# A hybrid decoder layer on eight cores: x handled first, own-row steps and splits reordered, z groups among the last splits, and the whole of w_ada's products on VectorE

### Which function is being tuned?

```python
cond = silu(c)
shift, scale, gate = split(cond @ w_ada + b_ada, 3)            # w_ada is 2048 x 6144
h = layernorm(x) * (1 + scale) + shift
rq, rk, rv, rg, hq, hf, hi, hg = split(h @ w_in, SPLIT_POINTS)  # w_in is 2048 x 7168
ret = rmsnorm(retention(rotary(rq), rotary(rk), rv)) * silu(rg) # 4 heads, keys 128, values 256
hgo = rmsnorm(hgrn2(hq, hf, hi, lower_bounds)) * w * silu(hg)   # 8 heads of 128
z = ALPHA * x + gate * (concat(ret, hgo) @ w_out)               # w_out is 2048 x 2048
out = layernorm(z) * ln_w + ln_b
```

### What was edited?

- `cond` and the bounds are made later: the small inputs are transposed after x tile 5 (`SMALLS_AFTER`), cond is made after x tile 6's normalization and the bounds after the first block of w_ada. TensorE's first wait is for the identity matrix alone, which SyncE now loads ahead of x (it stood first on ScalarE's queue).
- `mod_direct` is gone: VectorE multiplies all four k rows of each w_ada block, and only VectorE frees the buffers.
- Splits: x tiles 0 and 1 are split one step earlier (step 6 of rk 1); at step 7 stand own piece 2 of rg 2, the four pieces of rg 3 that are first used, then piece 3 of rg 2; its pieces 4 to 7 follow in rg 2's step 0. Before, pieces 2, 3, 4, x 0, x 1 and then the four of rg 3 stood at step 7.
- Loads: x tiles 2 and 3 are issued behind rg 2's last piece instead of ahead of its piece 4; the last four pieces of rg 3 go ahead of rg 2's piece 5, not 6.
- TensorE's own-row steps: rg 2 steps 0 to 3, rg 3 steps 0 to 3, rg 2 steps 4 to 7, `ret_sums(1)`, rg 3 steps 4 and 5; before, all of rg 2 and then rg 3, with `ret_sums(1)` in rg 3's step 3.
- `gt_shift`, `gate_diag` and `rot_own` lie in `v_buf`'s memory, and the first `gt_shift` waits for `ret_qk(0)` instead of the rotated queries.
- z groups 0, 1 and 2 (`residual`) stand behind VectorE's turn for the splits of w_out pieces 55, 59 and 63; group 3 stays at the end.

```diff
@@ -42,7 +42,7 @@
-ADA_DVE = 3
+SMALLS_AFTER = 5
...
@@ -120,6 +120,7 @@
+Z_AFTER = [len(OUT_ORDER) - 9 + 4 * nb for nb in range(3)]
...
@@ -146,10 +146,10 @@
-    assert done == rg2[5]
-    at[LAST_K, STEPS - 1] += [("x", G, 0), ("x", G, 1)] + LATE_OWN[:XE_SLOTS]
+    at[LAST_K, STEPS - 2] += [("x", G, 0), ("x", G, 1)]
+    at[LAST_K, STEPS - 1] = [("own", UNIT_NO["rg", 2], 2)] + LATE_OWN[:XE_SLOTS] + [("own", UNIT_NO["rg", 2], 3)]
...
-    at[u, 0] += [("own", u, kp) for kp in range(5, STEPS)]
+    at[u, 0] += [("own", u, kp) for kp in range(4, STEPS)]
...
@@ -175,7 +175,9 @@
-for _step in RING_STEPS + LATE_OWN + [("out", 0, j) for j in range(len(OUT_ORDER))]:
+_rg2 = [("own", LAST_OWN - 1, _kp) for _kp in range(STEPS)]
+for _step in ([step for step in RING_STEPS if step not in _rg2] + _rg2[:STEPS // 2] + LATE_OWN[:XE_SLOTS]
+              + _rg2[STEPS // 2:] + LATE_OWN[XE_SLOTS:] + [("out", 0, j) for j in range(len(OUT_ORDER))]):
...
@@ -388,9 +390,10 @@
-    gt_shift, r_at = place("gt_shift", TRIG, [P, 2 * W])
+    gt_shift, r_at = place("gt_shift", V_AT, [P, 2 * W])
...
-    assert r_at <= at
+    assert r_at <= V_AT + NK * P * 2
+    rot_own = [place(f"rot_own{i}", V_AT + 6 * KB + i * 256, [P, 1, 64])[0] for i in range(2)]
...
@@ -541,8 +545,7 @@
-                sp.wait_ge(ada_used, ADA_DVE * (i - ABUFS + 1))
-                sp.wait_ge(ada_pe_used, i - ABUFS + 1)
+                sp.wait_ge(ada_used, 4 * (i - ABUFS + 1))
...
@@ -608,6 +611,7 @@
+        sp.dma_start(ident[:], table_dram[:, 0:P]).then_inc(ident_in, 16)
...
@@ -626,15 +630,18 @@
-            if step in ((("own", UNIT_NO["rg", 2], 0)), ("own", UNIT_NO["rg", 2], 4)):
-                for k in range(2):
-                    x_load(2 * (step[2] // 4) + k)
-            if step == ("own", UNIT_NO["rg", 2], 3):
+            if step == ("own", UNIT_NO["rg", 2], 0):
+                x_load(0)
+                x_load(1)
+            elif step == ("own", UNIT_NO["rg", 2], 3):
...
-            if step == ("own", UNIT_NO["rg", 2], 6):
+            elif step == ("own", UNIT_NO["rg", 2], 5):
...
+            elif step == ("wa", G, 0):
+                x_load(2)
+                x_load(3)
...
@@ -656,9 +663,7 @@
-        pe.wait_ge(tables_in, 64)
-        pe.wait_ge(smalls_in, 64)
-        nc.tensor.transpose(sc0[:, 0:P], smalls[:], ident[:]).then_inc(smalls_turned, 1)
+        pe.wait_ge(ident_in, 16)
...
@@ -670,39 +675,25 @@
-        def mod_direct(j, part):
-
-            i = 4 * j + part
-            if part == 0:
-                if j >= 2:
-                    pe.wait_ge(mod_ready, j - 1)
-                elif j == 0:
-                    pe.wait_ge(smalls_placed, 1)
-                    pe.wait_ge(cond_ready, 1)
-            pe.wait_ge(ada_loaded[i % ABUFS], 32 * (i // ABUFS + 1))
-            for kk in range(ADA_DVE, 4):
-                k = 4 * part + kk
-                for c in range(4):
-                    last = mm((sc0, sc1)[j % 2][:, c:c + 1], ada_in[i % ABUFS][:, kk, c * P:(c + 1) * P], cond[:, k:k + 1],
-                              start=(c == 0 and part == 0 and kk == ADA_DVE), stop=False)
-            last.then_inc(ada_pe_used, 1)
-
...
-            pe.wait_ge(ada_used, 4 * ADA_DVE * (j + 1))
+            pe.wait_ge(ada_used, 16 * (j + 1))
+            if j >= 2:
+                pe.wait_ge(mod_ready, j - 1)
+            elif j == 0:
+                pe.wait_ge(smalls_placed, 1)
...
-                              start=False, stop=(part == 1))
+                              start=(i == 0 and part == 0), stop=(part == 1))
...
-        for part in range(4):
-            mod_direct(0, part)
+            if t == SMALLS_AFTER:
+                pe.wait_ge(smalls_in, 64)
+                nc.tensor.transpose(sc0[:, 0:P], smalls[:], ident[:]).then_inc(smalls_turned, 1)
...
-        for part in range(4):
-            mod_direct(1, part)
...
@@ -740,8 +731,6 @@
-                if u == 0 and kp < STEPS - 2:
-                    mod_direct(kp + 2, b)
...
@@ -934,7 +923,21 @@
-            for kp in range(STEPS - LATE_IN_G if u == LAST_OWN else STEPS):
+            if kind == "rg":
+                if u == LAST_OWN:
+                    own_step("own", LAST_OWN - 1, STEPS - 1)
+                    beside(u, 3)
+                    for kp in range(XE_SLOTS, STEPS - LATE_IN_G):
+                        own_step("own", LAST_OWN, kp)
+                else:
+                    for kp in range(STEPS // 2):
+                        own_step("own", u, kp)
+                    for kp in range(XE_SLOTS):
+                        own_step("own", LAST_OWN, kp)
+                    for kp in range(STEPS // 2, STEPS - 1):
+                        own_step("own", u, kp)
+                continue
+            for kp in range(STEPS):
...
@@ -1005,6 +999,15 @@
+            if t == SMALLS_AFTER:
+                act.wait_ge(smalls_turned, 1)
+                fn(smalls_t[:], sc0[:, 0:88], ACT.Copy).then_inc(smalls_placed, 1)
+                act.wait_ge(smalls_placed, 1)
+                fn(cond, smalls_t[:, 24:40], ACT.Exp, scale=-1.0).then_inc(cond_exp, 1)
+        act.wait_ge(lb_diff, 1)
+        fn(lbtmp, lbtmp, ACT.Exp).then_inc(lb_exp, 1)
+        act.wait_ge(lb_ready, 1)
+        fn(ln_upper, ln_upper, ACT.Ln).then_inc(ln_ready, 1)
...
@@ -1086,7 +1089,7 @@
-                act.wait_ge(rq_turned, RET_HEADS // 2)
+                wait_filled(act, "ret_qk", 0)
...
@@ -1337,40 +1340,41 @@
-        dve.wait_ge(smalls_placed, 1)
-        l0, l1 = smalls_t[:, 0:8], smalls_t[:, 8:16]
...
+        def make_cond():
+            dve.wait_ge(cond_exp, 1)
+            ts(cond, cond, 1.0, None, ALU.add)
+            dve.drain()
+            nc.vector.reciprocal(cond, cond)
+            dve.drain()
+            tt(cond, cond, smalls_t[:, 24:40], ALU.mult).then_inc(cond_ready, 1)
...
+        def make_bounds():
+            dve.wait_ge(lb_exp, 1)
...
-            for k in range(ADA_DVE):
+            for k in range(4):
@@ -1398,8 +1402,12 @@
+            if t == SMALLS_AFTER + 1:
+                make_cond()
...
+            if i == 0:
+                make_bounds()
...
@@ -1758,10 +1766,25 @@
+        def residual(nb):
+
+            if nb == 0:
+                dve.wait_ge(late_in, 16)
+                dve.drain()
+            cols = slice(nb * 512, (nb + 1) * 512)
+            dve.wait_ge(bank_done[nb], ALL_NO[LAST_K] + 1)
+            tt(z[:, cols], main[:, nb, :], gate_rows[:, cols], ALU.mult)
+            dve.drain()
+            stt(out=z[:, cols], in0=x_own[:, cols], scalar=ALPHA, in1=z[:, cols], op0=ALU.mult, op1=ALU.add)
+            dve.drain()
+            nc.vector.bn_stats(stats[:, 34 + 6 * nb:40 + 6 * nb], z[:, cols])
+
...
+            if j + OUT_LEAD in Z_AFTER:
+                residual(Z_AFTER.index(j + OUT_LEAD))
...
@@ -1772,16 +1795,7 @@
-        dve.wait_ge(late_in, 16)
-        dve.drain()
-        for nb in range(4):
-            cols = slice(nb * 512, (nb + 1) * 512)
-            dve.wait_ge(bank_done[nb], ALL_NO[LAST_K] + 1)
-            tt(z[:, cols], main[:, nb, :], gate_rows[:, cols], ALU.mult)
-            dve.drain()
-            stt(out=z[:, cols], in0=x_own[:, cols], scalar=ALPHA, in1=z[:, cols], op0=ALU.mult, op1=ALU.add)
-            dve.drain()
-            nc.vector.bn_stats(stats[:, 34 + 6 * nb:40 + 6 * nb], z[:, cols])
+        residual(3)
...
```

More of the change, by code:

```diff
@@ L131, in splits_at @@
     at, done = {}, START_SPLITS
-    rg2 = [RING_NO["own", UNIT_NO["rg", 2], kp] for kp in range(STEPS)]
     for u, n in AT_STEP:
@@ L360, in hymba_layer @@
     rot_all = [place(f"rot_all{i}", A0 + i * NPRE * 256, [P, NPRE, 64])[0] for i in range(2)]
-    rot_own = [place(f"rot_own{i}", A0 + 2 * NPRE * 256 + i * 256, [P, 1, 64])[0] for i in range(2)]
     assert r_at <= A0 + NK * P * 2
@@ L980, in _ @@
         nc.scalar.preload_act_table_set("natural_log_exp_and_others")
-        act.wait_ge(smalls_turned, 1)
-        fn(smalls_t[:], sc0[:, 0:88], ACT.Copy).then_inc(smalls_placed, 1)
-        act.wait_ge(smalls_placed, 1)
-        fn(cond, smalls_t[:, 24:40], ACT.Exp, scale=-1.0).then_inc(cond_exp, 1)
-        act.wait_ge(lb_diff, 1)
-        fn(lbtmp, lbtmp, ACT.Exp).then_inc(lb_exp, 1)
-        act.wait_ge(lb_ready, 1)
-        fn(ln_upper, ln_upper, ACT.Ln).then_inc(ln_ready, 1)
         def to_rstd(v, ready):
@@ L1337, in _ @@
         tt, ts, stt = nc.vector.tensor_tensor, nc.vector.tensor_scalar, nc.vector.scalar_tensor_tensor
[L1340 to L1365 removed]
+        def make_cond():
[5 more added lines that the diff above has]
+            tt(cond, cond, smalls_t[:, 24:40], ALU.mult).then_inc(cond_ready, 1)
+            l0, l1 = smalls_t[:, 0:8], smalls_t[:, 8:16]
+            tt(lower, l0, l1, ALU.max)
+            dve.drain()
+            tt(lbtmp[:, 0:8], l0, lower, ALU.subtract)
+            tt(lbtmp[:, 8:16], l1, lower, ALU.subtract)
+            dve.drain()
+            nc.vector.memset(half_pi, float(np.pi / 2)).then_inc(lb_diff, 1)
+        def make_bounds():
```

(11 more changed lines are left out.)

38 lines of the change are left out of this document (9 added, 29 removed).

### What does the profiler show before the change?

The page is one execution under the profiler, slowest core; times in us unless marked ns, Lnnn a source line. Parts: engine busy times, 40 slices in busy tenths (PEclk is TensorE's granted clock), DMA queues, the critical chain, the costliest instruction groups (busy, mean ns, idle before and its releaser), DMA issues. The chain is left out here.

```text
span 964.3 us, 13961 instructions; the slowest of 8 cores (953.9 to 964.3 us)
## 1 busy us (share of the span) xinstructions
PE 869.5 (90%) x5553; PEld 792.8 (82%) x5553; DVE 535.9 (56%) x890; ACT 377.9 (39%) x619; POOL 156.5 (16%) x186
## 2 busy tenths in 40 slices
PE   0366999999999999999999999999997799999992
PEld 0366888889988999889988899999996688787861
DVE  0876756544643364432744346454646567774866
ACT  0452423356322543236322463225333445542761
POOL 0000000000500023000410005072310522210331
PEclk9985577799999999999999999999997899999997
DMA  8939899433324433234333343344457245542991
GB/s 288 304 79 290 245 251 308 143 119 122 120 82 128 124 108 119 88 122 130 110 110 107 105 127 117 103 132 144 128 148 216 85 123 156 167 136 66 257 333 64
DMA packets 126961, 147.20 MB, mean 153 GB/s; under 512 B 7832, under 2 KB 104432, under 8 KB 125488
## 3 DMA queue, kind: packets, MB, share of 16 engines
q1 hardware_dynamic: 125520, 142.73, 48.7%
q0 software_dynamic: 512, 3.41, 0.9%
q10 hardware_dynamic: 864, 0.17, 0.1%
HBM read 145.23 MB, written 1.05 MB: 152 GB/s over the span
## 5 line engine op out<-in xcount | busy, mean ns | idle before, releaser
L1407 DVE TENSOR_TENSOR w_low<-w_raw,w_high 128x512 fp32r<-128x512 f32 x232 | 169.5, 755 | 221.3 <-ACT w_high L1016 220.6
L1016 ACT ACTIVATE w_high<-w_raw 128x512 fp32r<-128x512 f32 x238 | 145.8, 627 | 265.0 <-DMA w_raw<-w_in 254.7
L657 PE MATMUL main<-w_high,h_hi 128*128 128x256 f32 x768 | 219.1, 285 | 0.0
L657 PE MATMUL main<-w_high,h_lo 128*128 128x256 f32 x768 | 217.3, 283 | 0.0
L657 PE MATMUL main<-w_low,h_hi 128*128 128x256 f32 x768 | 217.3, 283 | 0.0
L657 PEld LDWEIGHTS main<-w_low,h_hi 128*128 128x128 f32 x768 | 147.3, 192 | 0.0
L657 PEld LDWEIGHTS main<-w_high,h_hi 128*128 128x128 f32 x768 | 147.3, 192 | 0.1
L657 PEld LDWEIGHTS main<-w_high,h_lo 128*128 128x128 f32 x768 | 147.3, 192 | 0.0
L657 PE MATMUL main<-h_hi,w_high 128*128 128x512 f32 x256 | 111.6, 436 | 0.7 <-DVE h_lo L1425 0.7
L657 PE MATMUL main<-h_hi,w_low 128*128 128x512 f32 x256 | 107.8, 421 | 0.0
L657 PE MATMUL main<-h_lo,w_high 128*128 128x512 f32 x256 | 107.6, 420 | 0.0
(11 more groups left out here) (306 smaller groups left out, 1558.9 us busy)
## 6 DMA issues: line engine op xcount, KB each, us to landing
w_raw<-w_in SPq DMA_DIRECT2D x216, 256.0 KB, 3.3
ada_in<-w_ada SPq DMA_DIRECT2D x64, 512.0 KB, 7.7
w_raw<-w_ada SPq DMA_DIRECT2D x64, 256.0 KB, 2.6
x_in<-x SPq DMA_DIRECT2D x8, 1024.0 KB, 18.1
ew_raw<-w_out SPq DMA_DIRECT2D x30, 256.0 KB, 10.4
x_raw<-x SPq DMA_DIRECT2D x16, 448.0 KB, 3.8
w_raw<-w_out SPq DMA_DIRECT2D x22, 256.0 KB, 12.7
xw_raw<-w_out SPq DMA_DIRECT2D x6, 256.0 KB, 10.4
```

Of the source, the lines that this page charges most:

```text
L657: return nc.tensor.matmul(*a, skip_group_check=True, **k)
L1016: fn(high_of(step), raw_of(step), ACT.Copy).then_inc(w_hi_ready, 1)
L1407: tt(low_of(step), raw_of(step), high_of(step).bitcast(F32), ALU.subtract).then_inc(w_lo_ready["dve"], 1)
```

### How long did it take before?

| | |
|---|---|
| runs, us | 972.54, 974.06, 1010.97; median 974.06 |
| the profiled execution | 966.06 us, span 964.3 us (core 3, the slowest) |
| spans of the cores 0 to 7, us | 954.6, 957.0, 959.3, 964.3, 953.9, 958.6, 958.2, 963.8 |
| busy share of the span | TensorE 90%, weight loads 82%, VectorE 56%, ScalarE 39%, GpSimd 16% |
| HBM read | 145.23 MB, 152 GB/s over the span |

### What happened to the run time?

The kernel now needs 3.0% less time.

The changed kernel takes 942.89 us in the median of four runs (939.16 to 948.31), the kernel before 973.3 us beside it. The ratio is 0.9696, with a 95% interval of 0.9614 to 0.9778: 3% faster, where 936 us (ratio 0.961 of 974.06) had been forecast, with a range of 920 to 955. Some executions of every kernel here are slower, with a lower granted clock on the cores of one die (the 1010.97 us among those before), and the ratios leave them out.

What follows compares the result with a forecast made beforehand. TensorE was taken as bound from 200 to 700 us, leaving start, 740 us and the end. Core 3: 964.3 - 24 - 15.5 - 4 = 920.8; median 974 - 38 = 936 us, range 920 to 955.

Steps and rivals of the forecast that it cites:

- When w_ada's additions begin: Start, core 3: with x loaded first, VectorE begins w_ada at 41.5 instead of 60.4 us.
- The loads become the pace: Start: loads at 291 GB/s pace w_ada, last block at 155 us, last additions ending at 158 instead of 182.95 us.
- The remaining 19 us of tail: Start: from w_ada's last additions to hq's first matmul, 19.1 us before and kept; bounds 15 to 24.
- Hq near 177 us on all cores: End of the start: unit hq's first matmul near 177 us on every core; core 3 had 202.0, a gain of 24.
- core 7 gains 15 there: Start, core 7: hq at 177 instead of 192.05 us if the loads let it, a gain of 15 us.
- VectorE alone: Start: all w_ada products on VectorE, taking 6.8 of 18.3 us a step off TensorE; 13.6 us a group on VectorE.
- Around 740 us: -15.5: Middle, rk 1's end to `keys_times_x(1)`: reordered splits and own steps and freed `gt_shift` save 15.5 us; bounds 11 to 17.5.
- the way to `keys_times_x(0)`: Middle: rg 2's first step at 730.3 us, 6.4 earlier; the chain to `keys_times_x(0)` then ends at 745.0 instead of 752.74.
- Z: -4: Output phase: z groups 0 and 1 fill VectorE's waits for loads, one group follows the last matmul, 4 us saved.
- From the core to the chip: Whole kernel: core 3 at 920.8 and core 7 at 929.3 us put the slowest core's span near 927.
- VectorE as pace at 148 us: Rival, start: loads are no limit, VectorE paces it at 148 us, 7 us more gained, 929 us total; chance 0.05.
- The slower one: Rival, whole kernel: TensorE idles more in hf 0, half clock continues into the full units, 994 us; chance 0.03.

Runs made afterwards that it cites:

- z_only: Only the z groups moved as in the change, against the kernel before, with its start and middle kept: ratio 0.9987, 963.14 us.
- after_again: The changed kernel run once more, unchanged, on the chip of some follow-up runs: ratio to the kernel before 0.9711, 935.04 us.
- after_beside: The changed kernel run again, unchanged, beside a kernel with 2 KB w_ada rows: ratio to the kernel before 0.9714, 939.73 us in the profiled execution.
- half_loads: The changed kernel loading only w_ada's shift columns, used for scale too, all arithmetic kept, values wrong: ratio to the kernel before 0.9532, 918.58 us.

### Why was the prediction right, and where it missed?

The side and the mechanisms came out, and the size within the range. The slowest core ended 10 us above the 927 taken for it. By its steps:

- **When w_ada's additions begin.** Forecast 41.5 us, measured 43.08. VectorE began its first x tile at 8.43 instead of 7.1 us and waited 0.84 us for the second; the tiles' 4.1 us each held.
- **The loads become the pace.** Forecast: last block at 155 us, last additions' end at 158, 291 GB/s. Measured: 158.2, 160.9 and 287 to 292. Half the bytes bring 16.5 us, so the load-bound reading is shown. The remaining 19 us of tail were 17: the loads' 3 us late and the tail's 2 us short nearly cancel, and that core 3's -24 came out is partly luck.
- **Hq near 177 us on all cores.** It was 177.7 to 182.4. So the step "core 7 gains 15 there" was too large, 11.4, by the loads of core 7 (283 GB/s over 50 to 140 us where core 3 had 292, last additions until 164.5 us). The -24 us of core 3 held to 0.3, but core 3 was the worst case of the eight; the mean gain was 16.
- **VectorE alone.** It was taken as part of the start's gain; by itself it is 2.5 to 4 of 16 us, within the scatter of the starts.
- **Around 740 us: -15.5.** It measured -13.6 on core 3 and -12.7 in the mean. The mis-sized term is the way to `keys_times_x(0)`: rg 2's first step came 0.85 us after rk 1, as forecast, but the chain from it on took 15.9 us where 14.7 had been taken (745.0 - 730.3), since the key rotation shared its time with GpSimd's centring:

```profile
711.06 1.99 POOL L1908 TENSOR_TENSOR x_raw<-x_raw,stats 128x896 f32<-128x896 f32 x1 [18.35 <-DMA x_raw<-x]
...
711.41 2.12 DVE L1481 TENSOR_TENSOR rot_all<-k_late,sin_t 128x448 f32<-128x448 f32 x1
...
713.45 0.61 DVE L1482 TENSOR_TENSOR k_late<-k_late,cos_t 128x448 f32<-128x448 f32 x1
```

  VectorE's product takes 2.12 us beside GpSimd's 1.99 us instruction and the next equal one 0.61: 1.5 us lost, half of the 3.3 that had been named from the earlier trace rows as the price, and not taken into the sum. It was not zero, and it belonged there. Nor is it chance: on seven of the eight cores one product of this rotation takes 1.94 to 2.16 us, begins during GpSimd's instruction and ends 0.47 to 0.49 us after it; on core 0 the stretch falls on VectorE's splits, four of which take 3.99 us (2.49 on core 1). The Trainium skill's SBUF page (SBUF: two separate sides) has the shared port pair for it; the trace agrees, with VectorE as the one that waits here. No run took GpSimd's instruction away.
- **Z: -4.** -4.9 on core 3, -3.0 in the mean, -4.2 in z_only against before. In the time of z_only alone it is -0.1% (-0.4 to +0.2): no measurement of the time shows it.
- **From the core to the chip.** This is the step that failed. The slowest core was put "between, near 927", from 920.8 and 929.3, and was 937.4. The sum for core 7 missed 3.6 us of start, 2.8 us in the projections and 2.4 us in the middle and g, and gained 0.6 in the output: 8.2 us, and the spans say 8.1. The projections were costed at nothing because they were untouched; on eight cores they hold 5 to 10 us of scatter, of which the stretches of lower clock and a core's waits for VectorE are the parts seen. In another profiled run the slowest core is another one (core 2 in after_again and after_beside), and the gain that the metric sees (26.9 us between the profiled executions, 30.4 between the medians) is near the mean's 27.8 us (958.7 to 930.9 in spans), not core 3's 43.

The rivals: VectorE as pace at 148 us was the next bound (146.4 in half_loads), not the first, as the loads stayed at 287 to 292 GB/s. The Trainium skill's HBM Reference (Specifications) would have had about 358; the start of no run here agrees, and in the output, from 880 to 900 us, the changed kernel's eight cores loaded at 294 to 329 GB/s. The slower one, a half clock that continues into the full units, didn't come, though a lower clock did, in another form.

### What carries over to other kernels?

Make the sum on the mean core, or on each: the core that looks worst in a stage gains most from mending that stage, and the metric then finds another core. When a stage's loads run at a share near 1 after the change, look at the packets (the rows that one load is made of) next; and a gain of 4 us at the end of a 960 us kernel on eight cores is read in the trace, as the time's own scatter is as large. A wait that is taken away by giving a tile another place (`gt_shift`) was worth as much here as the whole reordering around it.

### What was not expected of the hardware?

- A granted clock of 0.81 for 5 to 11 us at a time under full load, mostly on all cores of one die at once, and for 15 us and more in the output, in each of one chip's four profiles and in none of eight on three other chips.
- At a DMA share near 1, w_ada's 1 KB rows came at 274 to 293 GB/s and its 2 KB rows at 297 to 308, over 50 to 140 us of all eight cores, in three profiles of the changed kernel and the two with wide rows.
- A VectorE product that began during a GpSimd product of 1.7 to 2.2 us ended 0.47 to 0.49 us after it, on seven of eight cores, instead of taking 0.62 us.
- The same 256 KB pieces at the same GB/s cost core 0 a DMA share of 0.37 in one run and 0.45 in another, with 4.8 us of waits of TensorE for VectorE in the latter.
